# Moving part of an input projection in between the attention scores of the same loop step

### What is the reference?

```python
h = rms_norm(x, g_attn[l])
proj = h @ w_in[l]                         # 1024 -> 1376 columns
sq, sk, sv, mq_a, mkv_a, mk_r, memq = jnp.split(proj, SPLIT_POINTS, axis=-1)
# A: sliding-window attention, 8 heads of 64 on 2 kv heads, with sinks
qa = apply_rope(rms_norm(sq, ...), cos_a, sin_a); ka = apply_rope(rms_norm(sk, ...), cos_a, sin_a)
out_a = swa_sink_attention(qa, ka, va, swa_sinks[l])
# B: latent attention, 4 heads
qb = (rms_norm(mq_a, mla_q_a_norm[l]) @ mla_w_uq[l])     # 192 -> 384
kv = (rms_norm(mkv_a, mla_kv_a_norm[l]) @ mla_w_ukv[l])  # 128 -> 512
...
out_b = mla_attention(qb, kb, vb)
# M: cross-attention to 256 memory rows
out_m = memory_attention(qm, km, vm)
x = x + concat(out_a, out_b, out_m) @ w_o[l]
x = x + square(relu(rms_norm(x, g_ffn[l]) @ w_ff1[l])) @ w_ff2[l]
```

### Which lines change?

Cut 0 is made in two parts: blocks 0 to 5 stand where the whole cut stood, and block 6 follows the first score pair, block 7 the third. The latent matmuls no longer go singly behind each pair: the three of a block follow each other, behind the fourth, sixth and seventh pair. Where a step has no scores, blocks 6 and 7 follow at once; where it has no projection, only the latent matmuls are interleaved. The signal `projected` goes with block 7, `up_made` with the last of its group, and `scored` with the eighth pair, as before.

```diff
-                def cut(t, j):
+                def cut(t, j, ks=range(KD)):
                     a, z = CUTS[j]
                     ready = O["weights_ready"] if first(t) and j == 0 else None
                     prior = (t.n - 1) * N_ACT + 4 + 2 * j if j < 2 else t.n * N_ACT + 2
-                    wait(pe, n_act, prior)
-                    for k in range(KD):
+                    if ks[0] == 0:
+                        wait(pe, n_act, prior)
+                    for k in ks:
                         if ready:
                             ready(pe, k)
                         ins = products(pe, pP[(t.b + j) % 2][:, 0:z - a],
                                        [(xT_hi[t.b][:, k, :], xT_lo[t.b][:, k, :], W["in_hi"][:, k, a:z], W["in_lo"][:, k, a:z])],
                                        first=k == 0, last=k == KD - 1)
-                    ins.then_inc(projected, 1)
-
-                def up(t, j):
-
-                    k, e = j // 3, j % 3
-                    hi, lo = (uq_hi[:, k, :], uq_lo[:, k, :]) if k < 2 else (ukv_hi[:, :], ukv_lo[:, :])
-                    if first(t) and j == 0:
+                    if ks[-1] == KD - 1:
+                        ins.then_inc(projected, 1)
+
+                def up(t, k):
+
+                    if first(t) and k == 0:
                         wait(pe, up_lo, 3)
-                    ins = pe.matmul(pC[:, :] if k == 2 else pB[:, 0:LH * LD], (lat_hi, lat_hi, lat_lo)[e][:, k, :], (hi, lo, hi)[e],
-                                    start=j in (0, 6), stop=j in (5, 8))
-                    if j in (5, 8):
+                    if k == 2:
+                        products(pe, pC[:, :], [(lat_hi[:, 2, :], lat_lo[:, 2, :], ukv_hi[:, :], ukv_lo[:, :])]).then_inc(up_made, 1)
+                        return
+
+                    ins = products(pe, pB[:, 0:LH * LD], [(lat_hi[:, k, :], lat_lo[:, k, :], uq_hi[:, k, :], uq_lo[:, k, :])],
+                                   first=k == 0, last=k == 1)
+                    if k == 1:
                         ins.then_inc(up_made, 1)
 
                 def body(i, s):
                     t0 = tile_at(i, s)
                     if live(t0, NT):
                         wait(pe, x_lo_done, t0.n + 1)
-                        cut(t0, 0)
+                        cut(t0, 0, range(0, 6))
                     t = tile_at(i, s - 2)
                     if live(t, NT):
...
                             ins = pe.matmul(out, q, k_lo[t.b][:, g, pick, :], start=False, stop=True)
                             if b == NB8 - 1:
                                 ins.then_inc(scored, 1)
-                            up(t, b)
-                        up(t, 8)
+                            if b in (0, 2) and live(t0, NT):
+                                cut(t0, 0, range(6 + b // 2, 7 + b // 2))
+                            if b in (3, 5, 6):
+                                up(t, (3, 5, 6).index(b))
+                    elif live(t0, NT):
+                        cut(t0, 0, range(6, KD))
                     t = tile_at(i, s - 3)
```

### Where does the old version spend its time?

How to read it: one execution, slowest core, us unless ns; L and a number is a source line. 1 busy time by engine, 2 the same in 40 slices (tenths; PEclk the granted TensorE clock), 3 DMA queues, 4 the chain that set the end, 5 groups by cost and what they waited for, 6 DMA issues and landing times. The chain is left out here.

```text
span 2232.2 us, 31946 instructions
## 1 busy us (share of the span) xinstructions
PE 2154.1 (97%) x10152; PEld 1774.7 (80%) x10152; DVE 1431.3 (64%) x2068; ACT 1013.1 (45%) x1767; POOL 1076.2 (48%) x892
## 2 busy tenths in 40 slices
PE   8999999689999999979999989999999999999999
PEld 6899999567777777658888878888888888888887
DVE  5788888777665655368777687676653655344453
ACT  6566666456565556544433354333333323222221
POOL 2665665634455556546666656666445820020220
PEclk9999999789999999999999999999999999999999
DMA  6142342577557575485444464444477763233363
GB/s 237 37 119 81 84 114 62 136 219 218 178 187 223 161 229 167 137 276 186 155 155 155 156 235 157 154 155 156 163 261 261 258 224 114 95 132 129 136 220 119
DMA packets 291404, 370.65 MB, mean 166 GB/s; under 512 B 27280, under 2 KB 186192, under 8 KB 289488
## 3 DMA queue, kind: packets, MB, share of 16 engines
q1 hardware_dynamic: 291280, 369.08, 51.2%
HBM read 244.07 MB, written 124.93 MB: 165 GB/s over the span
## 5 line engine op out<-in xcount | busy, mean ns | idle before, releaser
L128 PE MATMUL bank<-f_t_hi,f_w_hi 128*128 128x512 f32 x896 | 350.2, 391 | 6.5 <-issue 4.0
L128 PE MATMUL bank<-f_t_hi,f_w_lo 128*128 128x512 f32 x896 | 349.1, 390 | 0.0
L128 PE MATMUL bank<-f_t_lo,f_w_hi 128*128 128x512 f32 x896 | 349.1, 390 | 0.0
L128 PE MATMUL bank<-f_w_lo,f_a_hi 128*128 128x512 f32 x896 | 348.6, 389 | 0.0
L128 PE MATMUL bank<-f_w_hi,f_a_hi 128*128 128x512 f32 x896 | 348.6, 389 | 0.0
L128 PE MATMUL bank<-f_w_hi,f_a_lo 128*128 128x512 f32 x896 | 348.5, 389 | 0.0
L2143 POOL TENSOR_TENSOR a_p_lo<-a_prob,a_p_hi 128x512 fp32r<-128x512 f32 (+1 forms) x192 | 227.9, 1192 | 229.5 <-DVE a_p_hi L2327 98.3
L1604 DVE TENSOR_TENSOR f_a_lo<-f_a_raw,f_a_hi 128x1024 fp32r<-128x1024 f32 x112 | 158.0, 1411 | 72.5 <-ACT f_a_hi L1531 72.4
L128 PEld LDWEIGHTS bank<-f_t_hi,f_w_hi 128*128 128x128 f32 x896 | 168.5, 188 | 43.9 <-issue 8.7
L1506 POOL TENSOR_TENSOR f_r<-f_r,f_y 128x512 f32<-128x512 f32 x24 | 42.1, 1790 | 325.4 <-DMA f_r<-s_x 325.4
L128 PEld LDWEIGHTS bank<-f_t_hi,f_w_lo 128*128 128x128 f32 x896 | 168.5, 188 | 35.3
(11 more groups left out here) (304 smaller groups left out, 4764.3 us busy)
## 6 DMA issues: line engine op xcount, KB each, us to landing
f_a_raw<-s_aop SPq DMA_DIRECT2D x112, 512.0 KB, 4.3
w_raw<-in_w_ff SPq DMA_DIRECT2D x64, 512.0 KB, 5.2
s_aop<-f_a SPq DMA_DIRECT2D x128, 256.0 KB, 4.4
s_aop<-f_s SPq DMA_DIRECT2D x96, 256.0 KB, 2.3
f_w_raw<-in_w_ff SPq DMA_DIRECT2D x64, 256.0 KB, 5.5
f_t_raw<-s_hop SPq DMA_DIRECT2D x14, 1024.0 KB, 8.4
f_r<-in_w_ff SPq DMA_DIRECT2D x48, 256.0 KB, 6.0
a_vals<-s_v SPq DMA_DIRECT2D x40, 264.0 KB, 4.5
```

The lines of the kernel that those rows point to most:

```text
L128: ins = pe.matmul(out, a, b, start=(first and j == 0), stop=(last and j == n - 1))
```

### What were the times without the change?

| | |
|---|---|
| time, median of 3 runs | 2232.29 us (2232.22 to 2233.93) |
| the profiled execution's own time | 2233.93 us |
| its span in the profile | 2232.2 us |
| TensorE busy | 2154.1 us (97%) |
| VectorE busy | 1431.3 us (64%) |
| ScalarE busy | 1013.1 us (45%) |
| GpSimd busy | 1076.2 us (48%) |
| mean granted TensorE clock | 0.985 |

### What happened to the run time?

The edit cost 0.75% of the run time.

| | before | after |
|---|---|---|
| time, median | 2233.1 us | 2250.26 us (2249.3 to 2250.53) |
| ratio after to before | | 1.0075, 95% interval 1.006 to 1.009 |
| the profiled execution's own time | 2233.93 us | 2249.16 us |
| its span | 2232.2 us | 2247.4 us |
| TensorE busy in the span | 2154.1 us | 2155.7 us |

The kernel became 17 us slower, twice what was forecast and above the forecast range. TensorE's busy time over the whole span is the same within 2 us. So almost nothing was added to its matmuls; it waits more.

What follows compares the result with a forecast made beforehand. TensorE set the pace at 23.52 us a tile; after the change a loop through VectorE, about 24.0 us, would. 0.5 us over 14 tiles is 7 us, plus about 1 for the last two: plus 8, 2240 us, range 2233.5 to 2246.

Steps and rivals of the forecast that it cites:

- TensorE's own sum would stay: Front stage, TensorE: the change removes no matmul and short matmuls remain as many, so moving them leaves its total unchanged.
- the loop would rise to about 24.0 us and set the pace: Front stage: the loop through TensorE and VectorE goes from 22.2 to about 24.0 us, above TensorE's 23.52 a tile.
- the 4.95: Last score pair after the change: eight units of 0.40 us, last up matmul and the cut's 1.42, about 4.95 us.
- 14 tiles would each pay 0.5 us: Steady tiles of the front stage: VectorE's pace adds 0.5 us a tile, 7 us over 14 tiles.
- the last two tiles would cost 1 us: The two tiles behind the last cut get their scores later too, about 1 us.
- the way from the maximum to k_lo is VectorE's work: From the start of the maximum over the scores to the end of the next tile's k_lo, VectorE works for 18.95 us.
- The way to no change that was named, a VectorE chain that shortens by itself: VectorE's chain shortens half a microsecond when its partners shift; loop fits under 23.52 us, time stays 2232 us; same 0.20.

### Why the prediction had the mechanism and missed the size

The forecast was 2240 us, 8 us more; the kernel took 2250.26 us against 2233.1, 17 us more.

**The main cause.** The eighth score pair moved behind six more matmuls of the cut and all nine latent ones, so VectorE's maximum starts 5.18 us after the first score in place of 3.21. That lengthens a loop: scores, maximum, VectorE's way to the next tile's k_lo, next scores. It needs 24.18 us in the written-out steps and up to 25.47 us in the hardware loop, more than TensorE's own 23.5 to 23.7. With the eight pairs put back together, and the cut still split, the kernel took 2231.31 us against 2233.31. That it came out so even is luck: over twelve full periods 3.7 of the 13.3 us that the change adds stay, as the cut still ends later, and the last two tiles, whose scores come earlier, give 4.1 us back. With TensorE's order left as it is and one GpSimd operation of the way halved, the kernel took 2238.27 us against 2234.21.

**That TensorE's own sum would stay: right within 0.1 us a step.** Its busy time is 2155.7 us against 2154.1. From the first score to the weighted sum it takes 4.96 us in a written-out step (367.09 to 372.05), against 3.52 before (356.41 to 359.93) with 1.42 us of the cut moved in between: 0.02 us more. The weighted sum itself, with the same matmuls, takes 1.43 us (372.05 to 373.48) against 1.36 (359.93 to 361.29); why stays open.

**That the loop would rise to about 24.0 us and set the pace: right in the written-out steps.** They take 24.18 us, since the maximum follows the first score by 5.18 us, where 4.95 and hand-overs had been counted (the terms named for the 4.95, eight times 0.40, one latent matmul of 0.23 and 1.42, add up to 4.85). The forecast for three periods of this kind is 1.5 us; they added 1.97.

**That 14 tiles would each pay 0.5 us: this is the step that failed.** The way from the maximum to k_lo's end was read once, 18.95 us, in a stretch of written-out steps, and taken for all. Seven periods touch the hardware loop, and added 10.06 us, 1.44 each in place of 0.5. In the loop that way to k_lo's start is 19.37 to 19.53 us instead of 18.68, and the score follows k_lo's end by 0.4 to 0.55 us instead of 0.05. The kernel before has the same longer way in its loop (19.36 us), with k_lo ready 0.93 us before the scores began, so nothing in its time told of it. With the loop written out, the changed kernel took 2241.7 us, 8.4 us over the kernel before: about the forecast's sum. The kernel before did not change when written out (2233.05 against 2233.31 us).

The way is longer in the loop by its hand-overs, on GpSimd as on VectorE. Two of GpSimd's operations in the kernel after, in a written-out step and then in the loop:

```profile
129.00 0.94 POOL L693 TENSOR_TENSOR p_v_own<-p_proj,p_v_own 128x128 fp32r<-128x128 f32 x1
130.03 0.85 POOL L694 TENSOR_SCALAR p_v_mix<-p_v_own 64x256 fp32r<-64x256 f32 x1
...
177.72 0.47 POOL L693 TENSOR_TENSOR p_v_own<-p_proj,p_v_own 128x128 fp32r<-128x128 f32 x1 [0.18 <-POOL p_v_own L692]
178.39 0.75 POOL L694 TENSOR_SCALAR p_v_mix<-p_v_own 64x256 fp32r<-64x256 f32 x1 [0.20 <-POOL p_v_own L693]
```

In the loop there is a gap of 0.18 to 0.20 us behind an operation that the next one waits for, and 0.1 us or less in the written-out step; the operations shown are themselves shorter in the loop (line 693 takes 0.47 us against 0.94), so it is the gaps that cost. From the end of VectorE's line 970, which releases GpSimd, to the end of GpSimd's scaling (line 712) it is 6.77 us in the loop (176.63 to 183.40) and 6.33 written out (127.82 to 134.15); the rest of the longer way stands at later hand-overs. The Trainium skill, "Runtime: NRT & Kernel Launch", section "Instruction fetch mechanics", says that a taken branch to code outside the instructions already fetched breaks the prefetch, and that kernels prefer full unrolling where possible. The runs agree that unrolling pays where these hand-overs lie on the path (2250.3 to 2241.7 us). The gaps in the rows stand at waits throughout the step; what share a branch has was not separated.

In the loop k_lo is also not the only place where the round trip closes. VectorE's operation that frees the buffer of TensorE's next transposes ends 12.69 us after the maximum, and with only the latent matmuls regrouped TensorE waited there 0.26 us a step and not for k_lo: the loop's periods grew from 23.7 to 24.2 us, the kernel from 2233.98 to 2238.81 us. The forecast had no such term.

**That the last two tiles would cost 1 us: right in kind.** They added 1.61 us.

**That the way from the maximum to k_lo is VectorE's work: wrong, though it did not enter the sum.** VectorE shows hardly any idle time there (0.21 us behind GpSimd's line 722), but part of its busy time is waiting. In a written-out step of the kernel after:

```profile
127.40 0.42 DVE L970 TENSOR_TENSOR p_lh<-p_lh,p_lturn 128x256 f32<-128x256 f32 x1
...
133.07 1.11 DVE L1000 TENSOR_TENSOR p_stat_l<-p_stat_l,p_kr_sum 128x4 f32<-128x4 f32 x1
...
136.90 0.56 DVE L1026 TENSOR_TENSOR p_lh<-p_lq,p_stat_l 128x384 f32<-128x384 f32 x1 [0.21 <-POOL p_stat_l L722]
...
139.63 0.39 DVE L906 TENSOR_TENSOR p_stat<-p_stat,p_consts 128x16 f32<-128x16 f32 x1
```

```profile
127.98 0.44 POOL L687 TENSOR_SCALAR p_kr<-p_proj 128x32 f32<-128x32 f32 x1 [5.84 <-DVE p_lh L970]
...
132.25 1.90 POOL L712 TENSOR_TENSOR p_prob<-p_prob,p_sums 128x1024 f32<-128x1024 f32 x1
...
135.22 1.64 POOL L722 TENSOR_TENSOR p_stat_l<-p_stat_l,p_consts 128x8 f32<-128x8 f32 x1
138.14 1.85 POOL L724 TENSOR_TENSOR p_lh<-p_lh,p_g_lat 128x768 f32<-128x768 f32 x1 [1.27 <-DVE p_lh L1028]
```

GpSimd begins behind VectorE's line 970 (127.82) and runs with hardly a gap to 136.86; VectorE's addition ends at 134.18, with GpSimd's scaling at 134.15, and its multiplication at 140.02, with GpSimd's line 724 at 139.99. So GpSimd's work covers 10.7 us (8.88 and 1.85) of the 18.96 from the maximum to k_lo's end. When four VectorE reductions were halved, these two operations became longer by about as much (1.43 and 0.84 us), and the time stayed at 2250.32 us. When GpSimd's scaling was halved, the addition took 0.24 us and the kernel 2238.27 us. The Trainium skill, "SBUF — State Buffer", section "Who interferes with whom", says that a VectorE instruction with two SBUF inputs contends with a GpSimd instruction that reads SBUF; both held operations are of that kind, and the trace agrees, with ends that fall 0.02 to 0.03 us behind GpSimd's.

**The way to no change that was named, a VectorE chain that shortens by itself:** it did not happen. The way to k_lo's start in the written-out steps is 18.66 to 18.84 us before and 18.68 to 18.69 us after.

### What carries over to other kernels?

When a producer's last result is moved back on an engine that is full, follow the result around until it comes back to that engine: if the round trip exceeds the engine's own step, the round trip is the new pace, though no matmul was added. Read the length of that trip in every kind of step the stage has, in the hardware loop as well as in the steps written out around it, since a slack hides the difference until the change uses it up. An engine that shows no idle time may still be held by another; a tiny operation with a long time, ending together with one of another engine, is the mark.

### What did the runs show that was not expected?

- The same two-step body is slower in the hardware loop where hand-overs between engines set the pace: 25.2 to 25.5 us a step there in the kernel after, 24.17 us written out. In the kernel before it is 23.7 and 23.53 us.
- A VectorE addition over 128x4 took 1.43, 1.11 or 0.24 us, according to when GpSimd's operation next to it ended, and the trace counts all of it as busy.
- Three matmuls of the cut behind a score pair, or three latent ones in a row, cost TensorE hardly more than where they stood: 4.96 us from the first score to the weighted sum, against 3.52 before and 1.42 for the six moved matmuls of the cut.
